# Expert layers of a two-layer encoder trunk: the hardware loops over the experts written out

### What is the reference?

```python
for e in range(N_EXPERTS):
    h = jax.nn.silu(xt @ w_gate[e]) * (xt @ w_up[e])
    y = y + combine[:, e:e + 1] * (h @ w_down[e])
```

### What was edited?

The loops over the middle experts on SyncE, GpSimd, ScalarE, VectorE and TensorE become Python loops, so that every expert's instructions are written out with constant addresses and constant semaphore counts. In `xt` the condition on an integer is narrowed, so that experts 2 and later still wait for the gather. The loops of the overfull part stay.

```diff
-            with sp_.Fori(1, E - 1) as e:
+            for e in range(1, E - 1):
                 load(0, e + 1, e + 1)
                 load(1, e + 1, e + 1)
                 load(2, e, e)
...
-            with pool.Fori(2, E - 1) as it:
+            for it in range(2, E - 1):
                 load_x(it + 1)
                 store_y(it - 2)
...
-            with act.Fori(2, E - 1) as it:
+            for it in range(2, E - 1):
                 step(it)
...
-            with dve.Fori(2, E - 1) as it:
+            for it in range(2, E - 1):
                 step(it)
...
             def xt(it):
-                if isinstance(it, int):
+                if isinstance(it, int) and it == 1:
                     pe.wait_ge(s("r_exp"), 5 * l + 5)
                 else:
                     pe.wait_ge(s("xe" + L), it * 16 - 16)
...
-            with pe.Fori(1, E - 1) as it:
+            for it in range(1, E - 1):
                 step(it)
```

### What does the profiler show before the change?

How to read it: one execution, slowest core, us unless ns; L and a number is a source line. 1 busy time by engine, 2 the same in 40 slices (tenths; PEclk the granted TensorE clock), 3 DMA queues, 4 the chain that set the end, 5 groups by cost and what they waited for, 6 DMA issues and landing times. The chain is left out here.

```text
span 1445.5 us, 17364 instructions
## 1 busy us (share of the span) xinstructions
PE 1254.8 (87%) x6833; PEld 967.7 (67%) x6833; DVE 996.9 (69%) x1061; ACT 709.3 (49%) x640; POOL 125.4 (9%) x189
## 2 busy tenths in 40 slices
PE   6899998798989999999196745899988999999985
PEld 6898888586467766667174644877854767777651
DVE  5885656545568877887778996442465678788857
ACT  4652323103367776677221734631353777777750
POOL 2000000000400000000300030000004000000012
PEclk9999999598999999999598786999989999999997
DMA  9532010242689999999736035351035999999957
GB/s 268 213 101 81 5 63 6 56 161 84 221 317 369 385 383 370 369 381 336 194 56 105 1 34 34 131 192 41 19 117 198 346 379 389 382 381 388 386 194 196
DMA packets 78927, 301.01 MB, mean 208 GB/s; under 512 B 22964, under 2 KB 40752, under 8 KB 66512
## 3 DMA queue, kind: packets, MB, share of 16 engines
q1 hardware_dynamic: 63128, 246.07, 48.8%
q0 software_dynamic: 15744, 54.18, 11.9%
HBM read 264.23 MB, written 33.64 MB: 206 GB/s over the span
## 5 line engine op out<-in xcount | busy, mean ns | idle before, releaser
L726 DVE TENSOR_TENSOR wlo<-raw,whi 128x4096 fp32r<-128x4096 f32 x92 | 406.6, 4421 | 131.0 <-ACT whi L633 131.0
L633 ACT ACTIVATE whi<-raw 128x4096 fp32r<-128x4096 f32 x92 | 333.6, 3628 | 121.8 <-DMA raw<-in_moe_w_down 110.8
L2425 PE MATMUL ps<-whi,xet_lo 128*96 128x512 f32 x528 | 213.2, 404 | 13.8 <-issue 13.2
L2427 PE MATMUL ps<-whi,xet_hi 128*96 128x512 f32 x528 | 208.9, 396 | 0.0
L2426 PE MATMUL ps<-wlo,xet_hi 128*96 128x512 f32 x528 | 208.8, 395 | 0.0
L2425 PEld LDWEIGHTS ps<-whi,xet_lo 128*96 128x96 f32 x528 | 87.2, 165 | 57.8 <-issue 25.0
L2425 PE MATMUL ps<-ft_hi,wlo 128*128 128x288 f32 x384 | 120.5, 314 | 3.3 <-DVE wlo L2170 3.3
L2426 PE MATMUL ps<-ft_lo,whi 128*128 128x288 f32 x384 | 117.4, 306 | 0.0
L2427 PE MATMUL ps<-ft_hi,whi 128*128 128x288 f32 x384 | 117.1, 305 | 0.0
L2427 PEld LDWEIGHTS ps<-whi,xet_hi 128*96 128x96 f32 x528 | 85.9, 163 | 36.6 <-issue 0.2
L2426 PEld LDWEIGHTS ps<-wlo,xet_hi 128*96 128x96 f32 x528 | 86.2, 163 | 33.6 <-issue 1.1
(11 more groups left out here) (463 smaller groups left out, 2128.9 us busy)
## 6 DMA issues: line engine op xcount, KB each, us to landing
raw<-in_moe_w_gate SPq DMA_DIRECT2D x32, 2048.0 KB, 10.0
raw<-in_moe_w_up SPq DMA_DIRECT2D x32, 2048.0 KB, 9.6
raw<-in_moe_w_down SPq DMA_DIRECT2D x32, 2048.0 KB, 10.0
yg<-ysb POOLq DMA_DIRECT2D x32, 384.0 KB, 5.8
xe<-xg POOLq DMA_DIRECT2D x28, 384.0 KB, 9.3
raw<-in_w_in_ab SPq DMA_DIRECT2D x16, 512.0 KB, 6.3
raw<-in_w_out_s SPq DMA_DIRECT2D x4, 2048.0 KB, 8.1
xg<-zeros POOLq DMA_DIRECT2D x4, 1536.0 KB, 14.6
```

The lines of the kernel that those rows point to most:

```text
L633: sa.activation(whi[q][:], raw[q][:], ACT.Copy).then_inc(s(f"hi{q}" + L), 1)
L726: v.tensor_tensor(wlo[q][:], raw[q][:], whi[q][:].bitcast(F32), ALU.subtract).then_inc(s(f"lo{q}" + L), 1)
L2425: te.matmul(out, l_lo, r_hi, start=first, stop=False)
L2427: return te.matmul(out, l_hi, r_hi, start=False, stop=last)
```

### How fast was the old version?

| | |
|---|---|
| median of 3 runs | 1447.08 us (1445.15 to 1448.65) |
| span of the profiled execution | 1445.5 us (its own time is not listed apart from the three runs) |
| instructions | 17364 |
| TensorE busy | 1254.8 us (87%) |
| VectorE busy | 996.9 us (69%) |
| ScalarE busy | 709.3 us (49%) |
| ScalarE's waits for down weights to land | 110.8 us |
| moved by DMA | 301.01 MB, mean 208 GB/s |
| mean granted TensorE clock | 0.923 |

### What did the forecast say?

The prediction took the chain through the weights (load, ScalarE's copy, VectorE's subtraction, reload) as the bound, with TensorE busy and the DMA engines full. It summed 1447.1 - 1 + 3.6 to about 1449.5 us, range 1442 to 1462.

### Did it help?

Slower: a run takes 0.78% more time than it did.

The kernel with the loops written out takes 1458.55 us (1456.88 to 1461.85), against 1447.87 us before (1445.15 to 1453.13), six runs each: a ratio of 1.0078, 95% interval 1.0058 to 1.0098. It is slower by 8.4 to 14.2 us.

A forecast was written before the change was run, and what follows sets the result against it.

The forecast's parts named there:

- code fetches that delay the chain of weights: Written-out code is fetched on the DMA engines, and a weight lands only when its slowest engine is done: 3.6 us added.
- The branches themselves are free: Ahead of TensorE's first product, at loop entry and back edge: a branch can hide at most in 0.10 us after VectorE's subtraction.
- SyncE issues a reload 0.1 us sooner: SyncE's reloads, 14 turns in two layers: 0.1 of 0.16 us spared, 2.8 us at most, 1 us with DMA engines full.
- 24 more code packets: Code fetches of the written-out loops: a guess of two thirds more than 38 packets, or 29 us of engine time.
- 3.6 us for them: Chain through the weights: one code fetch in eight delays it by its whole length, about 1.2 us; 3.6 us in sum.
- there is no slack to win: In the loop, TensorE busy 17.92 of 18.00 us and DMA full: no branch on TensorE, ScalarE or VectorE has slack to give.

### Why was the prediction right, and where its size was off?

The main cause: writing out TensorE's loop makes its code be fetched, 18 packets of about 16 KB more, 17 of them while the expert weights are loading in the loops; the weights then land later (gate 10.4 us instead of 10.0, up 10.2 instead of 9.6, down 10.5 instead of 10.0), and TensorE waits for them: its idle time in the loops grew from 15.6 to 25.8 us, with a span longer by 10.8 us. With TensorE's loop alone written out the kernel took 1462.67 us against 1446.90 us, ratio 1.0099 (1.0074 to 1.0123). With all loops written out except TensorE's the ratio was 1.0020 (0.9994 to 1.0046). With TensorE's loop written out by two experts (one packet more) it was 1.0002, by seven (8 packets more) 1.0036 (1.0014 to 1.0058), and wholly (18 packets) 1.0099. The full change is at 1.0078 (1.0058 to 1.0098). That TensorE's written-out code costs the time is shown by these runs. That the packets do it by delaying the weights is what the landings say, and weight loads with a packet under way landed 0.41 us later than others of the same trace; how one packet comes to cost so much is not shown.

The forecast was 1449.5 us, 1442 to 1462, slower by over 0.2% with a chance of 0.40, against 0.43 for no change within 0.2%; 1458.55 us was measured. The mechanism that the forecast added time for, code fetches that delay the chain of weights, is the one that came. Its size is not: the largest chance went to no change, and the measured time lies in the upper part of a range that was wide enough for it, which is luck as much as foresight. Point by point:

- *The branches themselves are free, because the wait that the trace calls "issue" ahead of TensorE's first product is VectorE's value, 0.10 us before.* This held. With the branches gone the 3.81 us at the place of the loop entry are 3.81 us still, the idle time of this name grew from 13.2 to 20.9 us, and every gap of TensorE over 0.1 us in the loops ends 0.10 us after a value of VectorE. With the loop written out by two experts the profile itself names VectorE's value as the releaser of 13.3 us of it.
- *SyncE issues a reload 0.1 us sooner, worth 1 us.* The step in time was right: from VectorE's end to the issue of a gate or down reload the traces have 0.16 us before and 0.03 after. The gain itself is not seen: SyncE, GpSimd, ScalarE and VectorE, written out together, gave a ratio of 1.0020 with an interval that reaches to 0.9994.
- *24 more code packets.* The traces have 18 on the queue that grows with TensorE's code and 7 of about 8 KB on the one that grows with the other engines' code: 25.
- *3.6 us for them, one fetch in eight delaying the chain by its whole 1.2 us, 0.15 us each.* This is the term that was mis-sized. The full change lost 0.0078 x 1447.87 = 11.3 us; over the 18 packets of TensorE's code, with nothing put down to the 7 others, that is 0.63 us each. With TensorE's loop written out by seven experts it is 5.2 us over 8, 0.65 each, and with TensorE's loop alone 14.3 us over 18, 0.8 each. It is as if every second packet, not one in eight, cost the whole 1.2 us. The waits show where: ScalarE waited 14.9 us more for landings, 8.6 for the up weights (9.9 us before) and 3.9 for the gate weights (0.5 before). (With TensorE's loop alone it was 23.7 us more, 12.6 of them for the down weights.)
- *TensorE is busy for 17.92 of 18.00 us and the DMA engines are full at a share of 1.00 and 385 GB/s, so there is no slack to win.* As a ceiling this was wrong, and the stretch that it was read from was a good one: over both loops TensorE was idle for 15.6 us. With one more transfer of 256 KB behind each down load the kernel took 1434.86 us against 1446.11 us, and a stretch of the loop moved 412 GB/s at a share of 1.01, with TensorE busy for 18.00 of 18.00 us and idle for 3.8 us over both loops. The share says that packets are under way, not that no more could be.

The terms as they stand add up to 1449.7 us, which the forecast rounded to 1449.5.

What stays open is how a packet costs that much. The simple account, by which 16 KB on one engine hold the last part of a weight for 0.6 us (16 engines at the 412 GB/s seen above, an estimate), gives the right size for code, but a piece of data of that size on one DMA engine for each expert cost only 0.14 us behind the down load (ratio 1.0027, 1.0011 to 1.0044) and 0.20 us ahead of it (1.0039, 1.0020 to 1.0058). Whether code is fetched by an engine that matters more, or the separate queue makes the difference, was not tried.

The Trainium skill, "Runtime: NRT & Kernel Launch", section "Instruction fetch mechanics", says that code comes in blocks of 16 KiB by a DMA queue of the sequencer's own, and that crossing such a block is mostly hidden. The sizes agree: 0.30 MB more in 18 packets. Hidden it is from TensorE, whose gaps over 0.1 us in the loops all end with a value of VectorE, but not from the kernel: 0.6 to 0.8 us a packet. The same page gives TensorE's memory as 128 KiB of code. With a body of seven experts, 8 packets in two layers or 64 KiB a layer for six experts more, the program brought packets in the first trip and none in the span of five experts of the second, which fits it (some 75 KiB in all, by estimate).

### What carries over to other kernels?

Before a hardware loop is unrolled for its branches, see which value the first instruction behind the branch waited for: if it starts 0.1 us after another engine's result, as here, the branch has at most that 0.1 us to give, whatever the label says. Code is traffic: where loads set the pace, count the code packets that unrolling adds (here each went with a loss of 0.6 to 0.8 us), or unroll so far only that the body is kept (by two experts here: one packet more and no loss seen). A DMA share of 1.00 is no proof of a bandwidth limit; a run with more bytes tests it.

### What did the runs show of the hardware that was not expected?

With one more transfer of 256 KB for each expert, in 16 pieces of 16 KB behind the down load, the weights landed sooner: medians of 9.5, 9.3 and 9.6 us for gate, up and down instead of 10.0, 9.6 and 10.0, and ScalarE's waits for the down weights fell from 110.8 to 58.3 us. The kernel gained 0.8% from it (ratio 0.9922, 0.9895 to 0.9950), though it moved 7.3 MB more. It was not found out why. It also tells against a simple count of bytes as the cause of the loss: one 16 KB piece for each expert cost 3.9 us (ratio 1.0027, 1.0011 to 1.0044) at the place where sixteen gained 11.
